# mLSTM / differential-attention decoder layer on 8 cores: the entry norm in two parts, 17 tiles ahead of the mLSTM and 16 inside its first eight steps

**Trace summary.** One profiled execution on the slowest core, in us unless ns is written; L12 is line 12 of the kernel. 1 busy time (PEld: TensorE's weight loads), 2 busy tenths in 40 slices (PEclk: granted clock), 3 DMA queues, 4 the chain that ended last, 5 costly groups with the idle time before them and its releaser, 6 DMA issues.

```text
span 1946.8 us, 43555 instructions; the slowest of 8 cores (1937.3 to 1946.8 us)
## 1 busy us (share of the span) xinstructions
PE 1850.1 (95%) x14891; PEld 1166.0 (60%) x15074; DVE 889.9 (46%) x1675; ACT 1004.1 (52%) x1630; POOL 441.0 (23%) x737
## 2 busy tenths in 40 slices
PE   3799899999999999999999999999999999999998
PEld 3577677777676776767676667444444444444443
DVE  5878788854444444353536362211136030312216
ACT  5666566657676776766676768211124303021134
POOL 2245555540000000000000000222211605143240
PEclk9799999999999999999999999999999999999999
DMA  9711531220101010000101010321269522222004
GB/s 252 200 34 29 83 60 29 42 42 7 23 8 21 10 21 10 15 16 5 27 4 24 7 24 12 69 43 23 44 146 200 87 43 44 44 44 44 1 12 162
DMA packets 103667, 98.00 MB, mean 50 GB/s; under 512 B 75080, under 2 KB 75848, under 8 KB 103328
## 3 DMA queue, kind: packets, MB, share of 16 engines
q0 software_dynamic: 22672, 41.78, 13.1%
q1 hardware_dynamic: 80784, 53.44, 10.6%
HBM read 112.04 MB, written 8.39 MB: 62 GB/s over the span
## 4 chain that ended last, share of the span: by engine, by line
PE 85%; DVE 4%; issue 4%; DMA 3%; ACT 2%; POOL 1%; SPq 0%; DVEq 0%; ACTq 0%; POOLq 0%
PE psum L1029 12%; PE psum L1051 12%; PE psum L1266 11%; PE psum L1411 11%; PE psum L1423 11%; PE psum L669 6%; PE psum L672 6%; PE psum L789 3%; PE psum L483 3%; PE psum L1337 3%; PE psum L674 3%; DVE big L518 2%; PE psum L806 2%; DMA big<-xl 2%; ACT big L1084 1%
## 5 line engine op out<-in xcount | busy, mean ns | idle before, releaser
L1084 ACT ACTIVATE big<-psum 128x1024 bf16<-128x1024 f32 (+3 forms) x640 | 557.8, 894 | 236.6 <-PE psum L1029 146.0
L1051 PEld LDWEIGHTS psum<-big 128*128 128x128 bf16 x4352 | 291.9, 98 | 110.0 <-issue 0.8
L1051 PE MATMUL psum<-big 128*128 128x129 bf16 x4352 | 349.2, 220 | 0.3 <-ACT big L1084 0.3
L1029 PE MATMUL psum<-big 128*128 128x512 bf16 (+3 forms) x1160 | 319.7, 343 | 15.2 <-ACT big L1084 9.1
L1460 DVE TENSOR_TENSOR big<-psum,big 128x512 f32<-128x512 f32 x128 | 88.4, 691 | 334.9 <-PE psum L1423 334.9
L1434 ACT ACTIVATE big<-psum 128x512 f32<-128x512 f32 x128 | 76.4, 597 | 308.6 <-PE psum L1411 305.8
L1266 PE MATMUL psum<-big 128*128 128x512 bf16 x1008 | 221.2, 379 | 0.9
L1411 PE MATMUL psum<-big 128*128 128x512 bf16 x1004 | 220.6, 379 | 1.1
L1423 PE MATMUL psum<-big 128*128 128x512 bf16 x1003 | 220.6, 379 | 1.1
L1386 POOL TENSOR_TENSOR big<-big 128x512 bf16<-128x512 f32 x128 | 133.6, 1044 | 194.3 <-ACT big L1434 194.3
L1411 PEld LDWEIGHTS psum<-big 128*128 128x128 bf16 x1024 | 100.2, 98 | 120.8
(11 more groups left out here) (140 smaller groups left out, 2208.1 us busy)
## 6 DMA issues: line engine op xcount, KB each, us to landing
big<-xl SPq DMA_DIRECT2D x48, 512.0 KB, 10.3
big<-w POOLq DMA_DIRECT2D x8, 2048.0 KB, 14.6
big<-w_blk POOLq DMA_DIRECT2D x48, 256.0 KB, 4.7
out<-big SPq DMA_DIRECT2D x16, 512.0 KB, 2.6
big<-w_vo POOLq DMA_DIRECT2D x8, 512.0 KB, 11.5
big<-w_am POOLq DMA_DIRECT2D x16, 256.0 KB, 6.2
big<-big SPq DMA_TRANSPOSE x172, 2.4
big<-vb SPq DMA_DIRECT2D x5, 512.0 KB, 8.0
```

The source lines that it names most:

```text
L1029: ins = e.matmul(bk[:, c0:512], lhsT=KTx[:, i * 128:(i + 1) * 128], rhs=QTx[:, m * 512 + c0:(m + 1) * 512], start=True, stop=True)
L1051: ins = e.matmul(oreg(a, u), lhsT=Pb[T % 3][:, a, u * 128:(u + 1) * 128], rhs=Vg[:, i, 0:129], start=(i == 0 and (u == 0 or (u == 3 and a ...
L1084: t_e.on(e.activation(out=Pb[T % 3][:, :, c0:512], in_=psum[:, 2 * (T % 2):2 * (T % 2) + 2, c0:512], func=AF.Exp, scale=0.125))
```

**Old kernel.**

| | before |
|---|---|
| time, median of 3 | 1969.25 us (1951.06 to 2206.7) |
| profiled execution's own time | 1947.87 us |
| its span (slowest core; range of the eight) | 1946.8 us (1937.3 to 1946.8) |
| busy share of the span: PE / PEld / DVE / ACT / POOL | 95% / 60% / 46% / 52% / 23% |
| DMA, mean over the span | 50 GB/s |
| chain that ended last: PE / DVE / issue / DMA / ACT | 85% / 4% / 4% / 3% / 2% |

**Task.**

```python
h    = rms_norm(x, norm_mix_g)                    # (4, 4096, 1024), rows scaled by 1/rms, times g
proj = h @ w_in                                   # q/k/v of attention, q/k/v/i/f/o of the mLSTM, merge gates
a_out = diff_attention(da_q, da_k, da_v, ...)
qk    = silu(causal_conv(concat(ml_q, ml_k), conv_w, conv_b))       # width 4
if_pre = ml_if + b_gates                          # input and forget gates, 4 heads each
m_out = mlstm(ml_q, ml_k, ml_v, if_pre[..., :4], if_pre[..., 4:], ml_o, ml_norm_g)
#   per chunk: b = cumsum(log_sigmoid(f));  C_new = decay * C + w * k v^T;  h = num / max(|den|, ...)
merged = sigmoid(g_a) * (a_out @ w_branch_a) + sigmoid(g_m) * (m_out @ w_branch_m)
x = x + merged @ w_out
x = x + square(relu(rms_norm(x, norm_mlp_g) @ w_ff1)) @ w_ff2
out = rms_norm(x, norm_final_g)
```

**Patch.** The first stage now handles tiles 0 to 16 and four q/k groups, one every third tile. Tiles 17 to 32 are transposed two per step in mLSTM steps 0 to 7, through one PSUM bank (bank 6), one copied out by ScalarE and the other by VectorE; their scaling runs on VectorE one step ahead (steps 0 to 6), their squares on ScalarE two steps ahead. The q/k groups in the meantime use bank 7 alone; the three groups that are no longer made ahead are made in steps 12 to 14, two per step. The gate chain runs in three batches: 16 tiles ahead of the mLSTM, 8 tiles spread over steps 4 to 7, 8 tiles over steps 8 to 11. The input tiles have six buffers in place of eight, and in steps 0 to 7 VectorE runs the convolution and the norm's work ahead of the state update.

```diff
...
     cst_tr = sig('cst_tr')
...
+    xin = [XA.take([128, 1024], F32) for _ in range(6)]
     TA = Arena(big, T0, TOT)
     hb = [TA.take([128, 1024], BF16) for _ in range(4)]
     junk = [TA.take([128, 1024], BF16) for _ in range(2)]
@@ -174,7 +174,7 @@
...
+            e.wait_ge(n_hb.h, n - 5)
+        if n == 0:
+            x_ld[0].on(e.dma_start(out=xin[0][0:96, :], in_=xh), 16)
+        else:
+            x_ld[n % 6].on(e.dma_start(out=xin[n % 6], in_=xl1[n - 1]), 16)
+
+    def norm_square(e, n):
+        r = rows(n)
+        e.wait_ge(x_ld[n % 6].h, 16 * (n // 6 + 1))
+        if n >= 2:
+            e.wait_ge(n_sq.h, n - 1)
+        n_sq.on(e.activation(out=junk[n % 2][0:r, :], in_=xin[n % 6][0:r, :], func=AF.Square, accum_out=scs[0:r, n:n + 1]))
+
+    def norm_root(e, n, k):
+        r = rows(n)
+        e.wait_ge(n_sq.h, n + k)
...
+    def norm_scale(e, n):
+        r = rows(n)
+        e.wait_ge(x_ld[n % 6].h, 16 * (n // 6 + 1))
+        e.wait_ge(n_rs.h, n + 1)
+        if n == 0:
+            e.wait_ge(gA_ld.h, 16)
+        if n >= 4:
+            e.wait_ge(n_tr.h, n - 3)
+        n_hb.on(e.scalar_tensor_tensor(out=hb[n % 4][0:r, :], in0=xin[n % 6][0:r, :], scalar=scr0[0:r, n:n + 1],
+                                       in1=gbcA[0:r, :], op0=ALU.mult, op1=ALU.mult))
+
+    def norm_transpose(e, n):
+        r = rows(n)
+        e.wait_ge(n_hb.h, n + 1)
+        if n == NPRO:
+            e.wait_ge(q_cv.h, 3)
+        if n >= NPRO:
+            if n % 2:
+                e.wait_ge(n_cpv.h, n // 2 + 1)
+            else:
+                e.wait_ge(n_cpa.h, n // 2)
+        elif n >= 4:
+            e.wait_ge((n_cpa if n % 2 else n_cpv).h, n // 2 - 1)
+        for kc in range(8):
+            ins = e.transpose(out=tbank(n)[:, kc * r:(kc + 1) * r],
+                              in_=hb[n % 4][0:r, kc * 128:(kc + 1) * 128], identity=identb[0:r, 0:r])
+        n_tr.on(ins)
+
+    def norm_copy_act(e, n):
+        e.wait_ge(n_tr.h, n + 1)
+        n_cpa.on(e.copy(out=hT[:, :, n - 1, 4:132], in_=tbank(n).rearrange("p (k t) -> p k t", k=8)))
+
+    def norm_copy_dve(e, n):
+        e.wait_ge(n_tr.h, n + 1)
+        if n == 0:
+            n_cpv.on(e.tensor_copy(out=hT[:, :, :, 1:4],
+                                   in_=tbank(0)[:, 0:768].rearrange("p (k t c) -> p k t c", k=8, c=3)))
+        else:
+            n_cpv.on(e.tensor_copy(out=hT[:, :, n - 1, 4:132], in_=tbank(n).rearrange("p (k t) -> p k t", k=8)))
...
+    def norm_gates(e, n):
+        i = n - 1
+        e.wait_ge((n_cpa if n % 2 else n_cpv).h, n // 2 + 1)
+        if n == 1:
+            e.wait_ge(wif_ld.h, 16)
+        for kc in range(8):
+            ins = e.matmul(pre_ps(i, i + 1), lhsT=hT[:, kc, i, 4:132], rhs=Wif[:, kc, :], start=(kc == 0), stop=(kc == 7))
+        return ins
+
+    def pre_ps(i0, i1):
+        if i0 < 16:
+            return bank(2)[:, 8 * i0:8 * i1]
+        return bank(5)[:, 264 + 8 * (i0 - 16):264 + 8 * (i1 - 16)]
...
+        for n in range(6, NPRO + 8):
+            norm_ld(e, n)
+            if n == 12:
                 bg_ld.on(e.dma_start(out=bg, in_=vb[:, VB_BG:VB_BG + 8].partition_broadcast(128)), 16)
-        gB_ld.on(e.dma_start(out=gbcB, in_=vb[:, VB_MLG:VB_MLG + 1024].partition_broadcast(128)), 16)
+                gB_ld.on(e.dma_start(out=gbcB, in_=vb[:, VB_MLG:VB_MLG + 1024].partition_broadcast(128)), 16)
...
+        norm_root(e, 0, 1)
+        for n in range(1, NPRO + 3, 2):
+            norm_root(e, n, 2)
             if n == 1:
                 load_qk(e, 0)
-            if n == 9:
...
+        for n in range(NPRO + 7):
+            if n < NPRO + 4:
+                norm_square(e, n)
...
+            if 4 <= n < NPRO + 4 and n % 2:
+                norm_copy_act(e, n - 4)
+            if n >= 11 and n % 3 == 2 and (n - 11) // 3 < NLEAD:
+                tap(e, (n - 11) // 3)
+            if n >= 14 and n % 3 == 2 and (n - 14) // 3 < NLEAD:
+                tanh(e, (n - 14) // 3)
...
+        for n in range(NPRO + 6):
+            if n < NPRO + 2:
+                norm_scale(e, n)
+            if 2 <= n < NPRO + 2 and n % 2 == 0:
+                norm_copy_dve(e, n - 2)
...
+            if n >= 10 and n % 3 == 1 and (n - 10) // 3 < NLEAD:
+                conv(e, (n - 10) // 3)
+            if n >= 13 and n % 3 == 1 and (n - 13) // 3 < NLEAD:
+                silu(e, (n - 13) // 3)
...
+        for n in range(NPRO):
+            norm_transpose(e, n)
+            if n >= 4:
+                norm_gates(e, n - 3)
+            if n >= 7 and n % 3 == 1:
+                qk_mm(e, (n - 7) // 3)
+        norm_gates(e, NPRO - 3)
+        norm_gates(e, NPRO - 2)
+        g_mm.on(norm_gates(e, NPRO - 1))
...
     def cum(j):
 
-        return max(NLEAD, min(NGT, LEAD + 1 + j))
+        return max(NLEAD, min(NGT, LEAD + 1 + j + min(3, max(0, j - 11))))
+
+    def qk_bank(n):
+        return bank(7 if NLEAD <= n < NLEAD + 10 else 6 + n % 2)
 
     def cols(n):
 
         return 128 * sum(cn for _, _, cn, _ in PARTS[n % NG])
+
+    GB = ((0, 16), (16, 24), (24, 32))
+    GSTEP = {8: 1, 12: 2}
...
+    def gate_cum(e, g):
+        i0, i1 = GB[g]
+        e.wait_ge(g_spd.h, 3 * g + 3)
+        psb, psg = cum_ps(g)
+        e.matmul(psb, lhsT=trif, rhs=SPt_f[:, 4 * i0:4 * i1], start=True, stop=False)
+        e.matmul(psb, lhsT=onesf, rhs=SPp_f[:, 4 * i0:4 * i1], start=False, stop=True)
+        g_cum.on(e.matmul(psg, lhsT=onesf, rhs=SPs_f[:, 2 * i0:2 * i1], start=True, stop=True))
+
+    def cum_ps(g):
+        i0, i1 = GB[g]
+        if g == 0:
+            return bank(3)[:, 0:4 * i1], bank(4)[:, 0:2 * i1]
+        return bank(5)[:, 400:400 + 4 * (i1 - i0)], bank(5)[:, 440:440 + 2 * (i1 - i0)]
...
+    def gate_log(e, g):
+        i0, i1 = GB[g]
+        e.wait_ge(g_pre.h, g + 1)
+        c = a_self.on(e.activation(out=tmpg[:, i0:i1], in_=pre[:, i0:i1, 4:8], func=AF.Exp, scale=-1.0))
+        e.wait_ge(a_self.h, c)
+        g_sp.on(e.activation(out=SPt[:, i0:i1], in_=tmpg[:, i0:i1], func=AF.Ln, bias=1.0))
...
+    def gate_exp(e, g):
+        i0, i1 = GB[g]
+        psb, psg = cum_ps(g) if g == 0 else (SPp_f[:, 4 * i0:4 * i1], SPs_f[:, 2 * i0:2 * i1])
+        e.wait_ge(g_tg.h, 3 * g + 1)
+        g_out.on(e.activation(out=As[:, i0:i1], in_=tmpg[:, i0:i1], func=AF.Exp))
+        g_out.on(e.activation(out=Ct[:, i0:i1], in_=psb.rearrange("p (i h) -> p i h", h=4), func=AF.Exp,
+                              bias=-math.log(0.25 * 128.0 ** -0.5)))
+        g_out.on(e.activation(out=Gd[:, i0 // 2:i1 // 2], in_=psg.rearrange("p (i h) -> p i h", h=4), func=AF.Exp, scale=-1.0))
...
-        if n >= 2:
+        if NLEAD <= n < NLEAD + 10:
+            e.wait_ge(q_cv.h, n)
+        elif n >= 2:
             e.wait_ge(q_cv.h, n - 1)
+        if n == NLEAD + 10:
+            e.wait_ge(n_cpv.h, NJ // 2 + 1)
+            e.wait_ge(n_cpa.h, NJ // 2)
...
-        e.wait_ge(n_hb.h, NJ)
-        gA_ld.on(e.dma_start(out=gbcA, in_=vb[:, VB_DAG:VB_DAG + 1024].partition_broadcast(128)), 16)
         for j in range(3):
             keys(j)
         for j in range(64):
+            if j < NST - 4:
+                norm_ld(e, NPRO + 2 * j + 8)
+                norm_ld(e, NPRO + 2 * j + 9)
+            if j == NST + 2:
+                e.wait_ge(n_hb.h, NJ)
+                gA_ld.on(e.dma_start(out=gbcA, in_=vb[:, VB_DAG:VB_DAG + 1024].partition_broadcast(128)), 16)
...
                 e.wait_ge(g_out.h, 1)
+            if j in GSTEP:
+                e.wait_ge(g_out.h, 3 * GSTEP[j] + 1)
...
+            if j < NST - 2:
+                norm_root(e, NPRO + 2 * j + 4, 2)
             root(j)
...
+                if 1 <= j <= NST:
+                    norm_gates(e, NPRO + 2 * j - 2)
+                    norm_gates(e, NPRO + 2 * j - 1)
+                if j in (6, 10):
+                    gate_cum(e, 1 if j == 6 else 2)
...
         for j in range(64):
+            if j < NST:
+                norm_transpose(e, NPRO + 2 * j)
             if j + 1 < 64:
                 stage_a(j + 1)
+            if j < NST:
+                norm_transpose(e, NPRO + 2 * j + 1)
             stage_b(j)
             for n in range(cum(j - 1), cum(j)):
                 qk_mm(e, n)
...
         for j in range(64):
+            if j in (5, 9):
+                gate_log(e, 1 if j == 5 else 2)
+            if j in (7, 11):
+                gate_exp(e, 1 if j == 7 else 2)
+                e.wait_ge(g_out.h, 6 if j == 7 else 9)
+            if j < NST:
+                for n in range(cum(j - 2), cum(j - 1)):
+                    tap(e, n)
             for n in range(cum(j - 4), cum(j - 3)):
                 tanh(e, n)
-            for n in range(cum(j - 2), cum(j - 1)):
-                tap(e, n)
+            if j >= NST:
+                for n in range(cum(j - 2), cum(j - 1)):
+                    tap(e, n)
+            if j < NST:
+                norm_copy_act(e, NPRO + 2 * j)
             if j + 1 < 64:
                 values(j + 1)
                 gate(j + 1)
```

(129 more changed lines are left out.)

**Effect.** The kernel now needs 2.3% more time.

The changed kernel is slower: 1.023 times the time of the kernel before, 95% interval 1.0186 to 1.0273, or about 46 us (median span of a die's cores 1987.9 and 1986.8 us, before 1941.8 and 1940.6 us). The loss is clear of the noise; whether it is over 2% the interval leaves open. The ratio leaves out executions in which a die of the chip ran several per cent longer at a lower clock, two of the four of the changed kernel (2169.4 and 2177.6 us); the other two took 1994.3 and 1995.0 us.

The account below looks back on a forecast made before the run. VectorE was taken to set the pace in the norm stage, TensorE in the mLSTM with VectorE close behind. Terms -32 + 25 + 4 + 6 = +3 us; with some allowance for contention 1960 us, range 1942 to 1984 us.

Parts of the forecast that it names:

- step 0 starts 32 us earlier: Ahead of step 0: removing 14 tile scalings, seven copies and three convolution groups saves 32 us; start near 70 us.
- the norm steps: mLSTM steps with norm work: 8.0 us each, 3.3 us more than before; seven and a lighter eighth give back 25 us.
- the gate batches: Two gate batches inside the mLSTM steps, with hand-overs between three engines: about 4 us given back.
- the doubled steps: Doubled q/k groups in mLSTM steps 12 to 14: about 2 us each, 6 us given back.
- the VectorE work was only moved: VectorE-bound work goes where TensorE still idles for it; overlap gains only 15 to 20 us of matmuls, eaten by new waits.
- strongest way to slower: Norm steps: single bank serialises transposes and copies with squares; 11 us steps, low clock, about 1995 us; slower by over 2%: 0.07.

**Why the prediction was wrong.**

It called for no real change, 1960 us within 1942 to 1984, from four terms: step 0 starts 32 us earlier, the norm steps give 25 us back, the gate batches 4, the doubled steps 6, together +3 us. The kernel came out 2.3% slower, near 1994 us, or +46. Three of the four terms were off, all to the same side; the doubled steps by 26 us, the norm steps by 12, the start by 8.

**The main cause: the steps that make two q/k groups cost 32 us, not 6.** The prediction priced them as VectorE work, three times 2 us. The work is near that size: VectorE was busy 27.6 us in steps 12 to 16, against 20.3 before. But these steps took 55.5 us where they took 23.5. With two groups to a step the waits close a ring within the step. This is one turn of it in the changed kernel, from one numerator matmul (L906) to the next (timeline of core 2: start us, us, engine line op; idle before it and what ended it in brackets):

```profile
188.87 0.27 PE L906 MATMUL psum<-big 128*128 128x257 bf16 x1
...
190.82 0.16 DVE L1050 RECIPROCAL big<-big 128x1 f32<-128x1 f32 x1
191.00 0.79 DVE L607 SCALAR_TENSOR_TENSOR big<-big 128x384 bf16<-128x384 f32 x1
...
191.71 0.47 DVE L1057 SCALAR_TENSOR_TENSOR big<-psum,big 128x256 bf16<-128x256 f32 x1
...
192.10 4.01 DVE L593 SCALAR_TENSOR_TENSOR big<-psum,big 128x384 f32<-128x384 f32 x6
...
194.29 4.51 PE L558 MATMUL psum<-big 128*128 128x393 bf16 x16 [4.70 <-DVE big L593]
...
198.65 1.91 PE L872 MATMUL psum<-big 128*128 128x256 bf16 x16
...
200.50 1.04 PE L889 MATMUL psum<-big 128*128 128x256 bf16 x8
...
200.84 0.42 DVE L1022 TENSOR_TENSOR big<-psum,big 128x256 bf16<-128x256 f32 x1 [4.73 <-PE psum L879]
...
201.38 0.27 PE L906 MATMUL psum<-big 128*128 128x257 bf16 x1
```

The q/k matmuls (L558) need a bank that the convolution of the group two back (L593) must have read. With one group a step that convolution lies in the step before. With two, it lies in the same step, behind the row scaling (L1050), the product (L607) and the token write (L1057) in VectorE's order, and the row scaling waits for the numerator. The next value matmuls (L872) and the next numerator stand behind the q/k matmuls in TensorE's order. So TensorE and VectorE take turns: TensorE idles 4.7 us, VectorE 4.7 us for the next scores (the multiply with the mask, L1022, waits for the score matmuls L879), and one turn takes 201.38 - 188.87 = 12.5 us. A step with one group takes 4.7 us, and the same doubled step took 8.05 us once the ring was open. The four accumulators close the ring a second time: the first tap of a new group waits for the product four groups back, which with two groups a step also falls in the same step.

That the ring of waits is it, and not the work, was shown from two sides. The catch-up (four q/k groups made ahead in place of seven, the other three made in steps 12 to 14) put alone into the old kernel, norm and gate chain untouched, made it 1.0124 times as long, 24 us, with the same 55.5 us in steps 12 to 16. The same kernel with the convolution ahead of the state update in those steps and six accumulators for those groups, but as many doubled groups, took 33.7 us there and 1.0019 in all. So 21.8 of the 32 us are the ring (8.0 of them TensorE's matmuls, busy 36.2 us at a granted clock of 0.82 with the ring closed and 28.2 us at 1.00 with it open), and some 10 us are left for the doubled work with its remaining waits, still more than the 6 of the prediction. The two changes were made together, so how the 21.8 us divide between the bank's wait and the accumulators' isn't shown.

**The norm steps took 10.0 us, not 8.0.** VectorE's work per step was foreseen well, 7.2 us against 29.39 / 4 = 7.3 us measured in steps 0 to 3 (core 2). The allowance of 0.8 us for waits was too small; it was 2.7. TensorE's program puts the first transposes ahead of the next step's value and score matmuls, and the transposes wait up to 2.2 us for VectorE's copy, which stands behind two scalings; VectorE then waits up to 2.4 us for the scores. Placing the transposes behind the value matmuls made these four steps 8.1 us each, with VectorE busy 89%; for the next four it did little (1 us in the median of the cores). The time did not show the gain (1.0222), because the slowest core of that run lost 5 us in one wait for a transfer after the mLSTM. Steps 0 to 8 took 37 us more than before, 25 were foreseen.

**Step 0 started 24 us earlier, not 32.** The prediction took 14 tiles and three groups at VectorE's pace of 40 to 60 us (and seven copies, where eight moved). The groups were sized well: leaving three of them out of the first stage of the kernel before made step 0 6.5 us earlier, 7 were foreseen. The 8 us are missing on the tiles, 17.8 us in place of 25. From 20 to 40 us VectorE was busy only 8 to 12 of 20 us on the eight cores of the changed kernel, 12 to 16 before, with the DMA engines full, at 231 to 247 GB/s against 285 to 296. Six input buffers in place of eight, the weight loads placed earlier among them, or the q/k groups that now come every third tile may be why. None was run alone.

**The gate batches show no large miss.** The last batch can be read: steps 8 to 12 lose 2.0 us. The batch before it runs inside the norm steps and can't be told from them: the step from numerator 4 to 5, in which its logarithm runs, takes 12.6 us, the one before it 10.4, but the one after it 7.5. What it costs for certain is seen on ScalarE, which loads a function table ahead of the logarithm and again ahead of the next tanh (L586), 2.6 us together (core 2):

```profile
127.88 0.22 ACT L483 ACTIVATE big<-big 128x32 f32<-128x32 f32 x1
128.17 1.28 ACT L485 ACT_TABLE_LOAD   x1
129.47 0.23 ACT L485 ACTIVATE big<-big 128x32 f32<-128x32 f32 x1
129.60 0.65 ACT L578 ACTIVATE big<-psum,big 128x384 f32<-128x384 f32 x1
130.28 1.28 ACT L586 ACT_TABLE_LOAD   x1
```

The Trainium skill, ScalarE: Activation LUTs, section What ACT_TABLE_LOAD costs, states 1283 ns for a load and a drain of 1380 ns with it. The trace agrees on the load, 1.28 us twice; of a drain it shows no more than 0.07 us idle ahead of the first load, and 0.02 us or less ahead of the second and behind both, and the measurement decides.

**Right in the prediction, and where it falls short:** the VectorE work was only moved, and new waits ate what the overlap gained. They ate more than that. Of the 24.3 us earlier start 17.8 come from the tiles, and steps 0 to 8 took 36.7 us more, 8 to 12 another 2.0 (medians of the eight cores): the split norm alone lost some 21 us. The catch-up lost the other 24 to 25, 32 in its steps less the 6.5 us of earlier start. So even with the ring open the change would lose, by adding these up, some 1.3%; that kernel wasn't run. The prediction's strongest way to slower was the one transposing bank with steps of 11 us, which gave about 1995 us. That this is the time measured is chance: the norm steps took 10.0 us and then 8.7, and the largest single miss, the catch-up, has no part in that way.

**What stays open.** Without the doubled steps, but otherwise changed, the kernel took 1.0161, where 1.007 was expected. Steps 12 to 17 did fall back to 23.6 us, but half was given back later, 7 us of it at step 21, where a transposing transfer of the keys took 11.2 us and held up TensorE. Such transfers hold up the kernel before as well (15.8 us on its slowest core), so part of every comparison after step 17 hangs on how long they happen to take. That run also stayed three groups fewer ahead and had four loads moved, so it doesn't say how much each does. Nor is it known why, in the changed kernel, the slowest core alone waits 9.5 us for a transfer after the mLSTM, where core 0 waits 4.8; that is most of the 5.5 us it loses there.

**What to carry to other kernels.**

Price a step of a software pipeline by its rings, not by its engines' sums: when one engine's buffer is freed by another engine two units back, doing two units in a step moves that wait from the step before into the step itself, and two engines that overlapped take turns (12.5 us a step, against 8.05 us for the same work with the ring open). Before catching up by doubled steps, place the freeing work ahead of what depends on the same step, and give it more buffers. Price it on both sides: work that is no longer done ahead also starts the next stage earlier (6.5 us here), and that gain belongs to its cost. When an engine's work is moved into a stage where another engine sets the pace, check first what share of the stage it already fills (VectorE 85% here); the overlap gains nothing beyond the idle time that is left.
